# A routed expert layer on one core: slot table by narrow products on chip, rows fetched one expert ahead

## The chip, the core and the metric

The kernel runs on one core of one Trainium2 chip. A core has a matrix engine (TensorE, PE in the profile, with its weight loads as PEld), a vector engine (VectorE, DVE), a scalar engine (ScalarE, ACT), GpSimd (POOL) and a queue engine (SyncE, SP) that here only issues transfers. Each follows its own list of instructions and waits on semaphores; 16 DMA engines move data between HBM and the on-chip memories. The metric is the device time of one execution in microseconds.

## The reference, cut to what matters

One step of a two-layer decoder on 320 token rows (256 of a prompt, 64 of samples), width 1024. Each layer is a token mixer and then a channel mixer. The second layer's channel mixer is a mixture of 8 SwiGLU experts of inner width 2816, of which each token takes two; the change lies there.

```python
def moe_swiglu(h, w_router, e_gate, e_up, e_down):
    probs = jax.nn.softmax(jnp.einsum('btd,de->bte', h, w_router).astype(jnp.float32), axis=-1)
    top_v, top_i = lax.top_k(probs, TOP_K)
    top_v = top_v / jnp.sum(top_v, -1, keepdims=True)
    combine = jnp.sum(jax.nn.one_hot(top_i, N_EXPERTS, dtype=jnp.float32) * top_v[..., None], axis=-2)
    y = jnp.zeros_like(h)
    for e in range(N_EXPERTS):
        y = y + combine[..., e:e + 1].astype(h.dtype) * swiglu(h, e_gate[e], e_up[e], e_down[e])
    return y
```

## The kernel before

All weights are float32 and come from HBM in chunks of 1 MB, 33 for each expert. ScalarE rounds a chunk to `w_hi` (`expert_hi`), VectorE writes what is left to `w_lo` (`expert_lo`), and each product is three matmuls (high by high, high by low, low by high). Raw chunks lie in a ring of four slots; three more are loaded early, so that seven chunks are on chip before the experts begin. SP asks for the next chunk of a slot as soon as `w_lo` of the old one is written. `w_hi` and `w_lo` have three slots (`SPL`).

An expert has 128 slots, each for one token that chose it. `posm` is a token's place in its expert, and `G[token, expert, slot]` is 1 where the place is the slot; `mark_slots(p)` makes it for two experts. The gathered rows are held transposed as `xg_hi` and `xg_lo`, for a pair of experts p at a time:

- pair 0 is made by `fill(rd, 0, f)`: four groups of matmuls of `tok_hi` and `tok_lo` (the 320 token rows) with `G`, then `gathered` on ScalarE (`xg_hi`) and VectorE (`xg_lo`);
- experts 2 to 7 are fetched by row: GpSimd's indirect transfer brings an expert's 128 rows from `h_rows` in HBM into `xrow` and PE turns them. This is done two experts ahead: at expert e for expert e + 2, e = 0 to 5.

For these fetches GpSimd writes `h_rows` as the high parts and then adds the low parts by accumulating transfers (L713 to L719), scatters token numbers by `place` to a table `slot_tokens` in HBM with six indirect transfers (L723), and reads the table back (L726). `slot_places` on VectorE computes `place`.

At the end of an expert, `scatter` multiplies its weighted output with `GT`, the slot-by-token matrix. `GT` and the slot's weight `wslot` come from `token_map` (L1438): three matmuls of `G` with `spread` (an identity beside the router's weights), two copies on ScalarE (L1903, L1905), and a reduction on VectorE (L2622).

The order of work on each engine is fixed by the code: `experts(rd)` exists once per engine, and its loops over experts e and column blocks b are written in step with one another. The loop over rounds repeats it when an expert has over 128 tokens. Between layer 1's mixer and the first expert matmul lies the router: `turn_tokens`, `places`, the choice on VectorE, and then the first `fill`.

Of the kernel before, what the change touches and what calls it, by code (L numbers as in the profile page):

```python
# [5 lines left out]
ALU = mybir.AluOpType  # L6
# [6 lines left out]
P = 128  # L13
# [13 lines left out]
def hybrid_trunk(nc, x_prompt, x_sample, state_hgrn, c_prompt, c_sample, w_ada, b_ada, w_in, w_out,  # L27
# [31 lines left out]
    MAX_ROUNDS = NT  # L59
# [116 lines left out]
    with ExitStack() as ctx:  # L176
# [82 lines left out]
        with ExitStack() as c2:  # L259
# [27 lines left out]
            spread = sb("spread", [P, NT, P + 2 * NE], F32R, c=c2)  # L287
# [4 lines left out]
            place = sb("place", [P, 2, NT], I32, c=c2)  # L292
# [14 lines left out]
        with ExitStack() as c5:  # L307
            xg0 = [sb("xg0_hi", [P, KD, 2 * P], F32R, c=c5), sb("xg0_lo", [P, KD, 2 * P], F32R, c=c5)]
            aT_hi = sb("aT_hi", [P, 4, P], F32R, c=c5)
            aT_lo = sb("aT_lo", [P, 4, P], F32R, c=c5)  # L310
            GT = sb("GT", [P, T], F32R, c=c5)
        xg_hi, xg_lo = ([a[i] for a in (xg0, xg1)] for i in range(2))
# [102 lines left out]
        rt_row = signal("rt_row")  # L415
        spread_ready = signal("spread_ready", 2)
        rt_sub = signal("rt_sub")
        rt_exp = signal("rt_exp")
        router_dve = signal("router_dve")
        CHOSEN, PLACED = range(2)  # L420
# [190 lines left out]
        def _(pool):  # L611
# [15 lines left out]
            for i, h in enumerate(LEVELS):  # L627
# [27 lines left out]
            link(pool.iota(token_id[:], pattern=[[P, NT]], base=0, channel_multiplier=1))  # L655
            link(pool.memset(no_token[:], 0))
            link(pool.memset(slot_token[:], 0))
            pool.dma_start(slot_tokens.rearrange("(p c) n -> p (c n)", p=P),
                           slot_token[:].rearrange("p r e -> p (r e)")).then_inc(token_io.sem, 16)
# [47 lines left out]
            pool.wait_ge(hp_ready.sem, hp_ready.at(DEPTH - 1, 7))  # L707
            for kk in range(KD):
# [3 lines left out]
            pool.wait_ge(h2_hi.sem, 2 * NT)  # L712
            pool.dma_start(h_rows[0:TP].rearrange("(t p) d -> p t d", p=P), tok_hi[:, 0:2, :].bitcast(F32)).then_inc(token_io.sem, 16)  # L713
            pool.dma_start(h_rows[TP:T], tok_hi[0:TS, 2, :].bitcast(F32)).then_inc(token_io.sem, 16)
            pool.wait_ge(token_io.sem, 16 * 3)
            pool.wait_ge(h2_lo.sem, 2 * NT)
            pool.dma_start(h_rows[0:TP].rearrange("(t p) d -> p t d", p=P), tok_lo[:].bitcast(F32),
                           accum_op=ALU.add).then_inc(token_io.sem, 16)
            pool.dma_start(h_rows[TP:T], tok_hi[TS:P, 2, :].bitcast(F32), accum_op=ALU.add).then_inc(token_io.sem, 16)  # L719
            pool.wait_ge(router_dve.sem, router_dve.at(0, PLACED))  # L720
# [4 lines left out]
            pool.wait_ge(token_io.sem, 16 * (5 + 2 * NT))  # L725
            pool.dma_start(slot_token[:].rearrange("p r e -> p (r e)"),  # L726
                           slot_tokens.rearrange("(c p) n -> p (c n)", p=P),
# [1976 lines left out]
```

## Time and profile before

| | |
|---|---|
| median of 3 runs | 1501.45 us (1497.73 to 1501.67) |
| the profiled execution's own time | 1502.26 us |
| its span, mean granted TensorE clock | 1500.5 us, 0.984 |
| PE, DVE, ACT, POOL busy | 96%, 78%, 61%, 5% of the span |
| DMA | 425.16 MB, 283 GB/s on average |
| router, first expert matmul | about 660 to 689 us, 689.5 us |

The profile is one execution. Times in its rows are microseconds from the span's start; a row with "x6" is six instructions put together; "[5.04 <-DVE w_lo L1957]" says that the engine stood idle 5.04 us before it and which instruction's end let it go on. A busy PE says little by itself, since matmuls overlap: where it is the limit, the distance between starts is what counts.

### The profile page before, as it was taken

To read this page: it belongs to the slowest core of one execution; us is meant where nothing else is said; L and a number is where in the kernel's file an instruction comes from. 1 tells how busy PE (TensorE), PEld (TensorE's weight loads), DVE (VectorE), ACT (ScalarE), POOL (GpSimd) and SP (SyncE) were. 2 spreads that over 40 slices of the span, in tenths; PEclk is the share of its full clock that TensorE was granted. 3 is DMA by queue.
4 is the path that set the end of the run, shared out by engine and by line. 5 is a ranking of instruction groups with operands and counts; after the bars stand their busy time and mean duration, and the time that the engine had idled before them with its cause. 6 is when DMAs were issued, how large, how long until landed. Compare 5 with 4: busy or idle time off the path is not lost.

```text
span 1500.5 us, 24670 instructions
## 1 busy us (share of the span) xinstructions
PE 1442.0 (96%) x9688; PEld 1261.6 (84%) x9688; DVE 1167.2 (78%) x1254; ACT 908.1 (61%) x867; POOL 73.7 (5%) x107
## 2 busy tenths in 40 slices
PE   5999999999999999998899999999999999999995
PEld 4899889999998999867688888888888888888884
DVE  1556886665668667858789889898898898988988
ACT  1646455333334665645677777776767767777774
POOL 3000000000000100013100000000000000000000
PEclk9999999999999999998999999999999999999998
DMA  9994296634544634568999999999999999999997
GB/s 332 354 331 152 85 340 228 228 135 169 166 143 170 204 128 156 172 225 151 333 381 363 352 377 348 360 369 344 372 351 352 381 344 364 359 345 365 353 377 275
DMA packets 221191, 425.16 MB, mean 283 GB/s; under 512 B 8399, under 2 KB 80265, under 8 KB 221078
## 3 DMA queue, kind: packets, MB, share of 16 engines
q1 hardware_dynamic: 215670, 405.46, 77.2%
q0 software_dynamic: 5408, 18.13, 3.9%
q8 instruction: 79, 1.29, 0.4%
q14 instruction: 34, 0.28, 0.0%
HBM read 414.10 MB, written 9.45 MB: 282 GB/s over the span
## 4 chain that ended last, share of the span: by engine, by line
PE 74%; DVE 8%; DMA 4%; ACT 3%; issue 2%; DVEq 0%; ACTq 0%
PE bank L831 14%; PE bank L833 14%; PE bank L832 14%; PE bank L834 7%; PE bank L835 7%; PE bank L836 7%; DVE w_lo L1957 2%; DMA raw_ring<-in_e_up_dram 2%; DMA raw_ring<-in_e_down_dram 1%; PE bank L980 1%; PE bank L1399 1%; ACT w_hi L1643 1%; PE bank L853 1%; ACT w_hi L1555 1%; DVE w_lo L1948 1%
## 5 line engine op out<-in xcount | busy, mean ns | idle before, releaser
L1957 DVE TENSOR_TENSOR w_lo<-raw_ring,w_hi 128x2048 fp32r<-128x2048 f32 x261 | 597.4, 2290 | 86.3 <-ACT w_hi L1643 85.0
L1643 ACT ACTIVATE w_hi<-raw_ring 128x2048 fp32r<-128x2048 f32 x262 | 502.9, 1920 | 222.8 <-PE bank L833 185.1
L831 PE MATMUL bank<-w_hi,xg_hi 128*128 128x512 f32 (+1 forms) x768 | 293.0, 381 | 3.9 <-DVE xg_lo L2495 2.7
L833 PE MATMUL bank<-w_hi,xg_lo 128*128 128x512 f32 (+1 forms) x768 | 287.7, 375 | 0.0
L832 PE MATMUL bank<-w_lo,xg_hi 128*128 128x512 f32 (+1 forms) x768 | 287.1, 374 | 0.0
L834 PE MATMUL bank<-act_hi,w_hi 128*128 128x320 f32 x720 | 227.8, 316 | 6.5 <-DVE act_lo L2012 6.0
L835 PE MATMUL bank<-act_lo,w_hi 128*128 128x320 f32 x720 | 223.6, 311 | 0.0
L836 PE MATMUL bank<-act_hi,w_lo 128*128 128x320 f32 x720 | 223.6, 310 | 0.0
L1948 DVE TENSOR_TENSOR w_lo<-raw_ring,w_hi 128x2048 fp32r<-128x2048 f32 x65 | 148.5, 2287 | 66.0 <-ACT w_hi L1555 65.9
L831 PEld LDWEIGHTS bank<-w_hi,xg_hi 128*128 128x128 f32 x768 | 144.6, 188 | 29.0 <-DVE xg_lo L2495 3.3
L833 PEld LDWEIGHTS bank<-w_hi,xg_lo 128*128 128x128 f32 x768 | 144.4, 188 | 27.7
L832 PEld LDWEIGHTS bank<-w_lo,xg_hi 128*128 128x128 f32 x768 | 144.8, 188 | 23.6
L1555 ACT ACTIVATE w_hi<-raw_ring 128x2048 fp32r<-128x2048 f32 x65 | 123.9, 1906 | 55.4 <-PE bank L836 54.3
L834 PEld LDWEIGHTS bank<-act_hi,w_hi 128*128 128x128 f32 x720 | 136.3, 189 | 16.2 <-issue 7.1
L831 PE MATMUL bank<-w_hi,aT_hi 128*128 128x512 f32 x352 | 139.7, 397 | 5.1 <-DVE w_lo L1957 5.0
L833 PE MATMUL bank<-w_hi,aT_lo 128*128 128x512 f32 x352 | 138.4, 393 | 0.0
L832 PE MATMUL bank<-w_lo,aT_hi 128*128 128x512 f32 x352 | 138.2, 393 | 0.0
L835 PEld LDWEIGHTS bank<-act_lo,w_hi 128*128 128x128 f32 x720 | 136.4, 189 | 0.2
L836 PEld LDWEIGHTS bank<-act_hi,w_lo 128*128 128x128 f32 x720 | 136.2, 189 | 0.0
L831 PEld LDWEIGHTS bank<-w_hi,aT_hi 128*128 128x128 f32 x352 | 66.6, 189 | 19.9 <-DVE w_lo L1957 5.9
L833 PEld LDWEIGHTS bank<-w_hi,aT_lo 128*128 128x128 f32 x352 | 66.6, 189 | 14.6
L832 PEld LDWEIGHTS bank<-w_lo,aT_hi 128*128 128x128 f32 x352 | 66.7, 189 | 13.3
(406 smaller groups left out, 1866.3 us busy)
## 6 DMA issues: line engine op xcount, KB each, us to landing
raw_ring<-in_e_up_dram SPq DMA_DIRECT2D x89, 1024.0 KB, 5.3
raw_ring<-in_e_gate_dram SPq DMA_DIRECT2D x88, 1024.0 KB, 5.6
raw_ring<-in_e_down_dram SPq DMA_DIRECT2D x88, 1024.0 KB, 5.5
raw_ring<-in_w_ada_dram SPq DMA_DIRECT2D x24, 1024.0 KB, 8.2
raw_ring<-in_w_in_dram SPq DMA_DIRECT2D x24, 1024.0 KB, 7.0
raw_ring<-in_w_ff_gate_dram SPq DMA_DIRECT2D x11, 1024.0 KB, 5.3
raw_ring<-in_w_ff_up_dram SPq DMA_DIRECT2D x11, 1024.0 KB, 5.2
raw_ring<-in_w_ff_down_dram SPq DMA_DIRECT2D x11, 1024.0 KB, 4.8
```

Source lines behind the costliest of these rows:

```text
L831: pe.matmul(out, xh, wh, start=start, stop=False)
L832: pe.matmul(out, xh, wl, start=False, stop=False)
L833: return pe.matmul(out, xl, wh, start=False, stop=stop)
L834: pe.matmul(out, wh, xh, start=start, stop=False)
L835: pe.matmul(out, wh, xl, start=False, stop=False)
L836: return pe.matmul(out, wl, xh, start=False, stop=stop)
L853: last = pe.matmul(b[32 * g:32 * g + 32, 0:P], cT[:, KD // 2 * half + kk, :], w[:, kk, g * P:(g + 1) * P], start=(half == 0 and kk == 0), ...
L980: last = pe.matmul(score_rows(i, t)[:, h, :], Z[:, h, t0:t0 + n], Z[:, h, t0:t0 + n], start=True, stop=True)
L1555: act.activation(w_hi[:, i % SPL, :], slot, ACT.Copy).then_inc(hi_ready.sem, 1)
L1643: act.activation(w_hi[:, (NSPLIT + i) % SPL, :], moe_raw(i % NR), ACT.Copy).then_inc(hi_ready.sem, 1)
L1948: dve.tensor_tensor(w_lo[:, i % SPL, :], raw_slot(landed["w", i][0]), w_hi[:, i % SPL, :].bitcast(F32), ALU.subtract).then_inc(lo_ready.se ...
L1957: dve.tensor_tensor(w_lo[:, r, :], moe_raw(i % NR), w_hi[:, r, :].bitcast(F32), ALU.subtract).then_inc(lo_ready.sem, 1)
```

## The change

Nothing of the token numbers goes through HBM any more. `slot_cols` holds for each token its number (two columns) and its router weights (16 columns). `slot_map` multiplies it once, during expert 0, with `G` of all eight experts: 24 matmuls of 18 columns, whose result is the token number and the weight of each slot. VectorE copies the numbers as integers (`slot_ids`, for the fetches) and as floats (`slot_id`), and makes `wslot` of all experts in one reduction (`slots_known`). `GT` is then made for each expert by comparing `token_iota` (0 to 319) with the slot's token (`slot_rows`). `h_rows` is stored plainly: GpSimd adds high and low part on chip (prompt rows), VectorE copies the sample rows out of the banks (`sample_rows`). Rows are fetched and turned one expert ahead, at e = 1 to 6. `slot_places`, `token_map`, the scatters and the table's load are gone. The update of `xT` on GpSimd stands behind the stores.

```diff
@@ GpSimd, behind the mixer
+            for i, (half, t) in enumerate(H2):
+                cols = slice(512 * half, 512 * half + 512)
+                if t < 2:
+                    dst = h_prompt[:, t, cols]
+                    pool.wait_ge(h2_lo.sem, i + 1)
+                    link(pool.tensor_tensor(dst, tok_hi[:, t, cols].bitcast(F32), tok_lo[:, t, cols].bitcast(F32), ALU.add))
+                else:
+                    dst = h_sample[TS * half:TS * half + TS, :]
+                    pool.wait_ge(h_copied.sem, half + 1)
...
+            link(pool.iota(token_id[:], pattern=[[P, NT]], base=0, channel_multiplier=1,
+                           allow_small_or_imprecise_dtypes=True))
+            pool.iota(token_iota[:], pattern=[[1, T]], base=0, channel_multiplier=0,
+                      allow_small_or_imprecise_dtypes=True).then_inc(consts.sem, 1)
             for kk in range(KD):
                 last = pool.tensor_scalar(xT[:, kk, :], xT[:, kk, :], lnA[:, DEPTH - 1, kk:kk + 1],
                                           lnA[:, DEPTH - 1, KD + kk:KD + kk + 1], ALU.mult, ALU.add)
             last.then_inc(x_ready.sem, 1)
-            pool.wait_ge(h2_hi.sem, 2 * NT)
-            pool.dma_start(h_rows[0:TP].rearrange("(t p) d -> p t d", p=P), tok_hi[:, 0:2, :].bitcast(F32)).then_inc(token_io.sem, 16)
...
-            for j in range(2):
-                for t, _, n in VTILES:
-                    pool.indirect_dma_start(slot_tokens, bass.IndirectOffsetOnAxis(ap=place[0:n, j, t:t + 1], axis=0),
-                                            token_id[0:n, t:t + 1], None).then_inc(token_io.sem, 16)
...
@@ TensorE
             def fill(rd, p, f):
...
                     if f % 2 == 0:
                         pe.wait_ge(h2_lo.sem, NT * (f // 2 + 1))
+                        pe.wait_ge(h_copied.sem, f // 2 + 1)
...
+            def slot_map(rd):
+                pe.wait_ge(cols_ready.sem, 2)
+                pe.wait_ge(G_ready.sem, G_ready.at(rd, 1))
+                for e in range(NE):
+                    for t, t0, n in VTILES:
+                        last = pe.matmul(bank[0][:, MW * e:MW * (e + 1)], G[0:n, t, e, :], slot_cols[0:n, t, :],
+                                         start=(t == 0), stop=(t == NT - 1))
+                last.then_inc(map_mm.sem, 1)
...
-                    more = e < NE - 2
+                    more = 0 < e < NE - 1
...
                         if b in (3, 4) and more:
-                            fill(rd, e // 2 + 1, 2 * (e % 2) + b - 3)
+                            fill(rd, (e + 1) // 2, 2 * ((e + 1) % 2) + b - 3)
+                        if b == 3 and e == 0:
+                            slot_map(rd)
...
-                        if b == 2:
-                            token_map(rd, e)
@@ ScalarE, ahead of the experts
-            act.activation(spread[:, 0:2, 0:P], ident[:].unsqueeze(1).to_broadcast([P, 2, P]), ACT.Copy)
-            act.activation(spread[0:TS, 2, P - TS:P], ident[0:TS, 0:TS], ACT.Copy).then_inc(spread_ready.sem, 1)
+            act.wait_ge(consts.sem, 4 + DEPTH)
+            act.activation(slot_cols[:, :, 0:2], token_id[:].unsqueeze(2).to_broadcast([P, NT, 2]), ACT.Copy).then_inc(cols_ready.sem, 1)
@@ VectorE
+            def sample_rows(half):
+                rows = slice(TS * half, TS * half + TS)
+                dve.tensor_copy(h_sample[rows, :], bank[1 + (NT * half + 2) % 4][rows, :]).then_inc(h_copied.sem, 1)
             tokens_low(3)
+            sample_rows(0)
             tokens_low(4)
             tokens_low(5)
+            sample_rows(1)
...
-            slot_places()
+            def slots_known(rd):
...
+                dve.wait_ge(map_mm.sem, map_mm.at(rd))
+                dve.tensor_copy(slot_ids[:], table[:, :, 0])
+                link(dve.tensor_copy(slot_id[:], table[:, :, 0]))
+                dve.tensor_reduce(wslot[:], weights, AX.X, ALU.add).then_inc(wsl_ready.sem, 1)
+            def slot_rows(rd, e):
+                if e:
+                    dve.wait_ge(sc_mm.sem, sc_mm.at(rd, KD * e - 1))
+                dve.tensor_scalar(GT[:], token_iota[:], slot_id[:, e:e + 1], None, ALU.is_equal).then_inc(GT_ready.sem, 1)
```

How the instructions stand on three engines. On GpSimd, between the last constant (`before`) and the loop over rounds, before:

```order
L704 AFFINE_SELECT before<-ones 128x128 [waits st_out1,st_out2,st_out0,st_out3,cv_out,sp_out]
L709 TENSOR_SCALAR xT<-xT,lnA 128x320 [waits hp_ready,hs_ready]
L709 TENSOR_SCALAR xT<-xT,lnA 128x320 x7
L713 DMA h_rows<-tok_hi 128x2x1024 [waits h2_hi]
L714 DMA h_rows<-tok_hi 64x1024
L717 DMA h_rows<-tok_lo 128x2x1024 [waits h2_lo,token_io]
L719 DMA h_rows<-tok_hi 64x1024
L723 DMA slot_tokens<-token_id,place 3072x1 [waits router_dve]
L723 DMA slot_tokens<-token_id,place 3072x1 x5
L726 DMA slot_token<-slot_tokens 128x24x1 [waits token_io]
```

and now (`accT` is the memory in which the rows to be stored are put together):

```order
L709 TENSOR_TENSOR accT<-tok_hi,tok_lo 128x512 [waits h2_lo,hp_ready,hs_ready]
L714 DMA h_rows<-accT 128x512 [waits pool_link]
L709 TENSOR_TENSOR accT<-tok_hi,tok_lo 128x512 [waits h2_lo]
L714 DMA h_rows<-accT 128x512 [waits pool_link]
L716 DMA h_rows<-accT 64x512 [waits h_copied]
L709 TENSOR_TENSOR accT<-tok_hi,tok_lo 128x512 [waits h2_lo]
L714 DMA h_rows<-accT 128x512 [waits pool_link]
L709 TENSOR_TENSOR accT<-tok_hi,tok_lo 128x512 [waits h2_lo]
L714 DMA h_rows<-accT 128x512 [waits pool_link]
L716 DMA h_rows<-accT 64x512 [waits h_copied]
L717 IOTA token_id 128x3
L719 IOTA token_iota 128x320 [waits pool_link]
```

Four additions on GpSimd stand where only transfers stood, the two iotas come behind all of them, and the eight `xT` instructions moved from ahead of the stores to behind the iotas.

On ScalarE, at the step from the router to the first gathered rows, before:

```order
L1606 ACTIVATE tok_hi<-bank 128x512 [waits h2_T] x2
L1819 ACTIVATE spread<-ident 128x2x128
L1820 ACTIVATE spread<-ident 64x64
L1916 TENSOR_LOAD rounds_i [waits rounds_ready]
...
L1828 ACT_TABLE_LOAD
L1828 ACTIVATE xg_hi<-bank 128x512 [waits gx_mm]
```

and now:

```order
L1596 ACTIVATE tok_hi<-bank 128x512 [waits h2_T] x2
L1810 ACTIVATE slot_cols<-token_id 128x3x2 [waits consts]
L1899 TENSOR_LOAD rounds_i [waits rounds_ready]
...
L1818 ACT_TABLE_LOAD
L1818 ACTIVATE xg_hi<-bank 128x512 [waits gx_mm]
```

What was two copies without a wait is one small copy that waits for GpSimd's second iota (`consts`), ahead of the table load and of the first gathered rows.

On VectorE, from the third low part of the token rows to the first `w_lo` of the experts, now (before, neither COPY stood there, and eleven instructions of `slot_places` stood ahead of the MEMSET):

```order
L2398 TENSOR_TENSOR tok_lo<-bank,tok_hi 128x512 [waits h2_hi]
L2445 COPY accT<-bank 64x512
L2398 TENSOR_TENSOR tok_lo<-bank,tok_hi 128x512 [waits h2_hi]
L2398 TENSOR_TENSOR tok_hi<-bank,tok_hi 64x512 [waits h2_hi]
L2445 COPY accT<-bank 64x512
L2452 TENSOR_TENSOR lg<-lg,red 128x24
...
L2458 TENSOR_TENSOR slot_cols<-lg,slot_cols 128x3x8 [waits dve_link]
L2635 MEMSET fmv 128x12
```

## Rows read from the trace of the kernel before

**Rows 1.** Windows: start:end, length, each engine's busy time (count), clock, DMA share, GB/s.

```profile
716.00:720.00 4.00, 0.45 (x3) 0.03 (x1) 0.86 (x1) 1.91 (x1) 0.33 (x1) 0.97 1.01 374
720.00:724.00 4.00, 2.51 (x6) 2.03 (x7) 4.00 (x9) 1.91 (x1) 0.19 (x1) 0.50 1.14 223
...
820.00:920.00 100.00, 100.00 (x483) 83.50 (x482) 90.05 (x62) 72.61 (x53) 0.95 (x1) 1.00 1.01 363
```

**Rows 2.** Timeline of PE in expert 0: start, length, instruction, idle time before.

```profile
715.84 0.39 PE L832 MATMUL bank<-w_lo,aT_hi 128*128 128x512 f32 x1
716.07 0.39 PE L833 MATMUL bank<-w_hi,aT_lo 128*128 128x512 f32 x1
721.49 0.79 PE L831 MATMUL bank<-w_hi,aT_hi 128*128 128x512 f32 x1 [5.04 <-DVE w_lo L1957]
...
726.68 0.60 PE L1399 MATMUL bank<-ident,aa 128*128 128x128 f32 x4
...
736.11 0.50 PE L831 MATMUL bank<-w_hi,xg_hi 128*128 128x512 f32 x1 [0.56 <-DVE w_lo L1957]
```

**Rows 3.** Timeline of ScalarE: table load, last `xg_hi`, the chunk behind the stall.

```profile
679.90 1.28 ACT L1828 ACT_TABLE_LOAD   x1
...
687.24 0.60 ACT L1828 ACTIVATE xg_hi<-bank 128x512 fp32r<-128x512 f32 x1 [0.59 <-PE bank L1361]
...
717.20 1.91 ACT L1643 ACTIVATE w_hi<-raw_ring 128x2048 fp32r<-128x2048 f32 x1 [5.66 <-DMA raw_ring<-in_e_down_dram]
```

**Rows 4.** DMA, 690 to 720 us: 40 slices' GB/s; issues, median us to landing.

```profile
GB/s 202 197 218 213 202 229 191 200 388 306 167 208 148 175 188 107 38 104 77 22 87 333 426 405 339 241 109 22 38 55 57 55 49 41 137 355 341 396 410 401
...
raw_ring<-in_e_gate_dram SPq DMA_DIRECT2D x2, 1024.0 KB, 18.5
slot_tokens<-token_id,place POOLq DMA_INDIRECT x6, 12.8
```

**Rows 5.** The chain that ended last: token map and turn, us each.

```profile
739.12 0.41 PE bank L1438 x3
...
745.22 0.44 PE bank L1399 x4
```

**Rows 6.** Timeline of VectorE from the router to the first `xg_lo`.

```profile
671.15 0.52 DVE L2425 TENSOR_TENSOR lg<-lg,red 128x24 f32<-128x24 f32 x1
...
681.20 0.18 DVE L2462 TENSOR_TENSOR lg<-lg,red 128x24 f32<-128x24 f32 x1
...
682.59 0.17 DVE L2474 TENSOR_SCALAR cmp<-col_iota 128x8 f32<-128x8 f32 x1
...
685.84 2.29 DVE L1957 TENSOR_TENSOR w_lo<-ahead_sil,w_hi 128x2048 fp32r<-128x2048 f32 x1 [0.95 <-issue]
688.16 1.89 DVE L2495 TENSOR_TENSOR xg_lo<-bank,xg_hi 128x512 fp32r<-128x512 f32 x3
```

**Rows 7.** Timeline of GpSimd: `xT`, first store, last scatter, the table's load.

```profile
666.89 4.75 POOL L709 TENSOR_SCALAR xT<-xT,lnA 128x320 f32<-128x320 f32 x8 [12.29 <-ACT hf L1622]
679.74 0.75 POOL L713 DMA_DIRECT2D h_rows<-tok_hi  x1 [8.09 <-ACT tok_hi L1606]
...
701.34 0.91 POOL L723 DMA_INDIRECT slot_tokens<-token_id,place  x1 [0.31 <-issue]
714.85 1.48 POOL L726 DMA_DIRECT2D slot_token<-slot_tokens  x1 [12.60 <-DMA slot_tokens<-token_id,place]
```

**Rows 8.** The only GpSimd addition of 128x512: shortest, median, longest ns.

```profile
L756 POOL TENSOR_TENSOR xtok<-xtok,ln_rows x2: 1262/1486/1709, 1492.2 to 1493.5; 128x512 f32<-128x512 f32 x2
```

**Rows 9.** Timeline of PE: expert 0's first chunk begins.

```profile
689.50 0.50 PE L831 MATMUL bank<-w_hi,xg_hi 128*128 128x512 f32 x1 [2.30 <-DVE xg_lo L2495]
```

**Rows 10.** Groups of VectorE, 640 to 1500 us: busy, mean ns, idle before.

```profile
L1957 DVE TENSOR_TENSOR w_lo<-raw_ring,w_hi 128x2048 fp32r<-128x2048 f32 x261 | 597.4, 2290 | 86.3 <-ACT w_hi L1643 85.0
...
L2454 DVE TENSOR_SCALAR G<-col_iota,lg 128x128 fp32r<-128x128 f32 x30 | 6.3, 284 | 0.1
...
L2622 DVE TENSOR_REDUCE wslot<-bank 128x1 f32<-128x6 f32 x8 | 1.3, 156 | 0.0
```

More of the change, by code:

```diff
@@ L1380, in gate_up @@
                         pe.wait_ge(ea_ready.sem, ea_ready.at(rd, n - 2))
-                if (kind, b) == ("gate", 0) and e % 2 == 0:
-                    pe.wait_ge(xg_lo_ready.sem, xg_lo_ready.at(rd, NF * (e // 2) + NF // 2 * (part + 1) - 1))
+                if (kind, b) == ("gate", 0) and e == 0:
+                    pe.wait_ge(xg_lo_ready.sem, xg_lo_ready.at(rd, NF // 2 * (part + 1) - 1))
+                if (kind, b) == ("gate", 0) and e > 1:
+                    pe.wait_ge(xg_lo_ready.sem, xg_lo_ready.at(rd, 2 * e + part))
                 out = bank[(1 if kind == "gate" else 3) + b % 2][:, 0:EB[b][1]]
@@ L1427, in last_down @@
                     last.then_inc(*((w_used.sem, 1) if half else (y_half.sem, 1)))
-            def token_map(rd, e):
-                if e:
-                    pe.wait_ge(sc_read.sem, sc_read.at(rd, KD * e - 1))
-                if e == 0:
-                    pe.wait_ge(spread_ready.sem, 2)
-                if e == 2:
-                    pe.wait_ge(G_ready.sem, G_ready.at(rd, 1))
-                for t, t0, n in VTILES:
-                    last = pe.matmul(bank[0][:, MW * t + P - n:MW * (t + 1)], G[0:n, t, e, :], spread[0:n, t, P - n:MW],
-                                     start=True, stop=True)
-                last.then_inc(GT_mm.sem, 1)
+            def slot_map(rd):
[6 more added lines that the diff above has]
+                last.then_inc(map_mm.sem, 1)
             def scatter(rd, e, m):
@@ L1871, in experts @@
                 for e in range(NE):
-                    more = e < NE - 2
+                    more = 0 < e < NE - 1
                     used(rd, e, "gate", 0, 0)
@@ L2486, in _ @@
-            slot_places()
+            link(dve.tensor_copy(slot_cols[:, :, 2:2 + NE], comb))
+            dve.tensor_tensor(slot_cols[:, :, 2 + NE:MW], comb, slot_cols[:, :, 2:2 + NE].bitcast(F32),
+                              ALU.subtract).then_inc(cols_ready.sem, 1)
+            def slots_known(rd):
+                table = bank[0][:, 0:MW * NE].rearrange("p (e c) -> p e c", c=MW)
+                weights = (bank[0][:, 2:2 + (MW + 1) * NE].rearrange("p (e c) -> p e c", c=MW + 1)[:, :, 0:2 * NE]
+                           .rearrange("p e (g n) -> p e g n", n=NE)[:, :, :, 0])
+                dve.wait_ge(map_mm.sem, map_mm.at(rd))
+                dve.tensor_copy(slot_ids[:], table[:, :, 0])
+                link(dve.tensor_copy(slot_id[:], table[:, :, 0]))
+                dve.tensor_reduce(wslot[:], weights, AX.X, ALU.add).then_inc(wsl_ready.sem, 1)
@@ L2572, in experts @@
                 for e in range(NE):
-                    more = e < NE - 2
+                    more = 0 < e < NE - 1
                     used(rd, e, "gate", 0, 0)
@@ L2610, in experts @@
                             mark_slots(b + 1)
+                        if e == 0 and b == 3:
+                            slots_known(rd)
+                            slot_rows(rd, 0)
                         if e == 4 and b == 1:
@@ L2619, in experts @@
                             used(rd, e, "up", b, 1)
[L2620 to L2624 removed]
+                        if b == 2 and e:
+                            slot_rows(rd, e)
                         if e == NE - 1 and b == 4:
```

127 lines of the change are left out of this document (42 added, 85 removed).

## The prediction

> **What bounds the kernel now.** I read the windows first. In the middle of the experts PE is busy for the whole of its 100 us at a clock of 1.00, VectorE for 90 and ScalarE for 73 [rows 1]. There the distance between the matmuls' starts is the limit, and only work taken off PE itself saves time. Expert 0 is different. From 716 to 720 us PE works for 0.45 us out of 4, and in the next window its granted clock has fallen from 0.97 to 0.50 of full speed [rows 1], that is from the 2.4 GHz level to the 1.2 GHz level. PE's timeline shows the cause one step back. The matmul that should have followed the one at 716.07 starts at 721.49 and was waiting for a `w_lo` [rows 2]. That `w_lo` waited for ScalarE's `w_hi`, which waited 5.66 us for a chunk of `e_down` to land [rows 3]. So the experts begin with a late weight transfer, although seven chunks were loaded ahead.
>
> Why it is late is in the DMA view. In the stretch from 690 to 720 us, two chunks of the next expert weights took a median of 18.5 us to land, and each of the six scatters 12.8 us. Between 710.2 and 715.5 us (the 28th to the 34th slice, 0.75 us each) the whole core moved 22 to 57 GB/s [rows 4]. The rate is back at 355 GB/s in the slice from 716 us. GpSimd's timeline ties that to the slot table. The last scatter is issued at 701.34, and the table's load follows at 714.85, after a wait of 12.60 us for the scatters [rows 7]. The low rate ends with the scatters.
>
> **The change, part by part.**
>
> *The stall.* The scatters, the table's load and the accumulating stores go. What it cost PE: the distance from 716.07 to 721.49 is 5.42 us where 0.23 us is usual (715.84 to 716.07), so 5.19 us. Then one chunk, twelve matmuls, took from 721.49 to 726.68 us, 5.19 us at half clock where 12 x 0.23 = 2.76 us would do, so 2.43 us. A later wait of 0.56 us for `w_lo`, at 736.11, is its tail [rows 2]. Together 8.2 us. I take all of it. Without the scatters, the chunks are asked for at the rate at which PE uses them, about one in 2.76 us, and a rate of 355 to 410 GB/s [rows 4] brings 1 MB in 2.6 to 3.0 us, with seven chunks in hand.
>
> *The token maps.* Eight maps of 0.41 us on the path go, 3.3 us. The 24 matmuls of 18 columns come. No row has that shape. Above, the four transposes of a turn take 0.44 us, 0.11 us each [rows 5], which makes 24 x 0.11 = 2.6 us, and these stream 128 columns. Below, taking off the time of 110 columns at 0.23 us per 512, 0.05 us, leaves 0.06 us each, 1.4 us. The change here is from -1.9 to -0.7 us. I take -0.7, since the transposes load just such 128-column weights as `G`. It waits for no one: the last `mark_slots` stands a whole block b earlier in VectorE's list.
>
> *Vector work per expert.* Comparing 320 columns replaces a reduction of 0.16 us. `mark_slots` takes 0.28 us for 128 columns, so the comparison costs between 0.28 and 2.5 x 0.28 = 0.71 us, at most 0.55 us more per expert [rows 10]. VectorE stood idle 86.3 us in front of its 261 `w_lo`, waiting for ScalarE [rows 10], which covers it. Were that cover gone it would cost 8 x 0.55 = 4.4 us. ScalarE loses two copies per expert and is not the bound. The turned rows of experts 2 to 7 only move by one expert. They were and remain twelve groups of transposes, and a fetch is still asked for a whole expert ahead.
>
> *The start.* This is where the change adds a wait on the path. PE's first expert matmul starts at 689.50, released by `xg_lo` [rows 9]. Behind the router, VectorE loses `slot_places`: from 682.59 to the 0.95 us ahead of 685.84 [rows 6], 2.3 us. It gains two copies of the form of an `xg_lo`, 0.63 us each [rows 6]. Taken alone that would make it 1.0 us earlier. But the first `xg_hi` on ScalarE now stands behind `slot_cols`, and that behind all of GpSimd's stores. Queued there are the table load and all four `xg_hi`, for which VectorE and PE wait.
>
> GpSimd can go on when VectorE has made the first `sample_rows`. The three low parts end at 681.2, so the first of them at 679.9; with the copy it is 680.5. To this I add 0.7 us for the router: the subtraction at 671.15 took 0.52 us where its like at 681.20 took 0.18 [rows 6], and it ended at 671.67, when GpSimd's `xT` block ended (666.89 + 4.75 = 671.64) [rows 7]. Now an addition of 1.26 to 1.71 us [rows 8] can start at about 670.8 in the same place, as soon as the second low part is there, and lasts 0.5 to 0.9 us past that end.
>
> The Trainium skill's page "SBUF — State Buffer", section "SBUF: two separate sides", speaks against this part of the change: GpSimd and VectorE lock a shared pair of ports for a whole instruction, and the loser stands still, if VectorE's instruction has two inputs in SBUF. The two ends above agree with that rule; by it every addition on GpSimd may hold up VectorE, and a `w_lo` an addition, which is the first rival below.
>
> From 681.2, GpSimd has four stores of 0.75 us [rows 7], two additions of 1.49 [rows 8] and the iotas, for which I take 0.7 (the 128x320 `xT` instructions took 4.75 / 8 = 0.59 us each [rows 7]). It ends at 687.9. ScalarE's small copy (0.2), the table load (1.28), two `xg_hi` (0.6 each) [rows 3] and one `xg_lo` (0.63) come to 691.2, 1.7 us later than now. The lower bound, without the router's 0.7 and with the shorter addition, is +0.5. The upper one is the rival's, +6.4. I take +1.7.
>
> **Sum**, against the profiled execution's own 1502.26 us: -8.2 - 0.7 + 1.7 = -7.2, 1495.1 us. That execution is 0.8 us above the median of the runs. I predict 1495.0.
>
> **The rivals.**
>
> *Additions and `w_lo` hold each other up.* If the first `w_lo` (2.29 us [rows 6]) begins just ahead of GpSimd's last addition and holds it, ScalarE's copy comes 2.3 us later and the start is at +4.0. PE then idles over 4 us between the last `fill` and the first chunk. It kept its clock over 2.30 us [rows 9] and lost it in the stall of 5.04 us, so a slow chunk of 2.4 us may follow: +6.4. The time is 1502.26 - 8.9 + 4.0 to 6.4, 1497.4 to 1499.8. For it: the blocked subtraction. Against it: the last addition should begin near 684, and the first `w_lo` near 685. It is what the Trainium skill's rule of the shared ports, named above, would make of this place.
>
> *The change does not do what it says.* The stall is not the scatters' but a shortage of rate, and the chunks of expert 0 stay late. Then 1502.26 - 0.7 + 1.7 = 1503.3. Against it: 22 to 57 GB/s is no shortage of rate, and from 716 us the core moves 341 GB/s and more [rows 4].
>
> *Slower: ScalarE waits so long for GpSimd that it eats all of the gain.* The point is a loss of 8.9 us at the start, of which 2.4 is the slow chunk, so the copy must come 4.8 us after 687.9. With additions of 1.71, stores of 1.48 as the table's load took [rows 7], and the lock of 2.29 us it comes 2 x 0.22 + 4 x 0.73 + 2.29 = 5.7 us late: 1503.2. Beyond 0.3%, at 1506, a further 3 us would be needed, as from a router held up more than once.
>
> **How the numbers follow.** About 0.3%, 4.5 us, is what a measurement of this kernel can tell from no change, so faster means below 1497. Forecast 0.75, with a range of its own from 1491.9 (map -1.9, start +0.5, and the 0.8 by which the profiled execution stands above the median) to 1497; mutual lock 0.12; stall stays 0.08; slower mechanism 0.05. The range 1491.5 to 1499.8 holds the first two and leaves out 0.13. Faster 0.75. The same 0.21: the lock, the stall that stays, and a little of the last. Slower 0.04.
>
> **What would show it.** Right: no wait over 1 us of PE for `w_lo` in expert 0 and a clock of 1.00 from the first chunk to its end; weight loads there landing in 3 to 7 us instead of 10 to 20, and no stretch below 100 GB/s; 24 matmuls near 0.11 us and no L1438; the first expert matmul near 691, released by an `xg_lo` behind ScalarE, with `slot_cols` at about 688 behind the second iota; the steady windows unchanged. The subtraction in the router ends when GpSimd's second addition does. Wrong: late chunks with no scatter in flight, a first matmul after 693, or a fall of the clock behind the 24 small matmuls, which would take another 2.4 us.

## The result: slower, and where the profile after loses it

The changed kernel took 1511.24 us in the median of 5 runs (1508.61 to 1512.32), the kernel before 1501.26 us on the same chip. The ratio is 1.0072, with a 95% interval of 1.0058 to 1.0086: slower by some 10 us, where I had predicted 1495.0. Its profiled execution took 1508.8 us with a span of 1506.9.

The stall is gone. The windows that had 0.45 and 2.51 us of PE's work in 4 us [rows 1] are full now, and the scatters' low rate [rows 4] has gone too. First the windows of the changed kernel (columns as in the group of before), then its DMA view from 690 to 720 us.

```profile
692.00:694.00 2.00, 2.00 (x6) 1.60 (x5) 2.00 (x2) 0.46 (x1) 2.00 (x2) 0.50 0.00 0
...
716.00:720.00 4.00, 4.00 (x19) 3.21 (x17) 4.00 (x9) 3.10 (x2) 0.00 (x0) 1.00 1.00 342
720.00:724.00 4.00, 4.00 (x21) 3.26 (x20) 4.00 (x3) 2.88 (x3) 0.00 (x0) 1.00 0.86 279
...
746.00:748.00 2.00, 2.00 (x6) 1.56 (x6) 0.14 (x1) 0.00 (x0) 0.00 (x0) 0.57 1.03 401
...
820.00:920.00 100.00, 100.00 (x476) 82.30 (x474) 89.25 (x59) 71.96 (x50) 0.95 (x1) 1.00 1.00 358
```

```profile
GB/s 0 0 0 0 0 0 142 218 399 407 333 380 426 431 186 333 421 421 273 330 401 393 98 0 0 0 22 0 0 85 183 401 404 341 120 328 382 401 303 363
...
raw_ring<-in_e_gate_dram SPq DMA_DIRECT2D x2, 1024.0 KB, 5.1
```

The zeros in the rate are no stall: chunks land in 5.1 us, and PE waits for none. The loss stands in the last window, where nothing seems wrong: PE busy for the whole 100 us, clock 1.00, but 476 matmuls where there were 483 [rows 1]. The distance between matmuls has grown. In each of these matmuls a tile of `xg` or `aT` is loaded into TensorE first (the stationary operand), and 512 columns of weights are streamed past it. PE's timeline shows the growth in the same chunk of `down` of expert 4, as the first and the last of twelve matmuls; first before, then after:

```profile
1134.41 0.39 PE L831 MATMUL bank<-w_hi,aT_hi 128*128 128x512 f32 x1
...
1136.90 0.39 PE L833 MATMUL bank<-w_hi,aT_lo 128*128 128x512 f32 x1
```

```profile
1135.02 0.39 PE L821 MATMUL bank<-w_hi,aT_hi 128*128 128x512 f32 x1
...
1137.60 0.40 PE L823 MATMUL bank<-w_hi,aT_lo 128*128 128x512 f32 x1
```

Eleven distances take 2.49 us before, 226 ns each, and 2.58 after, 235 ns each. The durations, 0.39 and 0.40, say nothing, since ends are modelled; the starts do. There are some 3000 such matmuls, so each ns on all of them is worth about 3 us. The mean distance between starts, over all pairs of neighbours of 512 columns and one kind (without those over 0.30 us, which are waits or half clock), is after 234 ns for every kind, and before 228 for `aT` and for `xg` of experts 0, 1, 4 and 5 (buffer `xg0`), but 233 for `xg` of experts 2, 3, 6 and 7 (`xg1`). Same instruction, same data type, other buffer: that pointed at addresses.

The declarations of the change, which the diff further up leaves out, move them:

```diff
         w_rt = sb("w_rt", [P, KD, NE])
-        slot_token = sb("slot_token", [P, MAX_ROUNDS, NE], I32)
-        no_token = sb("no_token", [P, NE], I32)
-        token_id = sb("token_id", [P, NT], I32)
```

Smaller losses stand in the rows around the start and the slot map. PE's timeline of the changed kernel:

```profile
690.57 0.50 PE L821 MATMUL bank<-w_hi,xg_hi 128*128 128x512 f32 x1 [3.41 <-DVE xg_lo L2484]
...
692.38 0.63 PE L821 MATMUL bank<-w_hi,xg_hi 128*128 128x512 f32 x1
692.81 0.63 PE L822 MATMUL bank<-w_lo,xg_hi 128*128 128x512 f32 x1
...
741.71 4.15 PE L1427 MATMUL bank<-slot_cols,G 128*128 128x18 f32 x24
745.79 0.50 PE L821 MATMUL bank<-w_hi,xg_hi 128*128 128x512 f32 x1
...
746.84 0.63 PE L821 MATMUL bank<-w_hi,xg_hi 128*128 128x512 f32 x1
747.27 0.63 PE L822 MATMUL bank<-w_lo,xg_hi 128*128 128x512 f32 x1
```

Twice the distance is 0.43 us for some eight matmuls, at the 1.2 GHz level (0.50 and 0.57 in the windows above): behind 3.41 us of idling, and behind the 24 small matmuls, during which PE was never idle. They took 4.08 us until the next large one started, 0.17 each.

### The profile page after: what moved, and what is told of

Read it like the earlier page. It is cut to its first block, busy times and chain, and to the rows that moved or that the text cites. A ratio compares the mean times of both kernels' runs of the same rounds, so it can differ in the third digit from the quotient of the medians.

```text
span 1506.9 us, 24617 instructions
## 1 busy us (share of the span) xinstructions
PE 1450.8 (96%) x9688; PEld 1261.9 (84%) x9688; DVE 1171.0 (78%) x1248; ACT 904.3 (60%) x850; POOL 69.1 (5%) x102
## 4 chain that ended last, share of the span: by engine, by line
PE 78%; DVE 6%; ACT 3%; issue 2%; DMA 1%; POOL 0%; DVEq 0%; ACTq 0%; POOLq 0%
PE bank L821 16%; PE bank L823 16%; PE bank L822 16%; PE bank L824 7%; PE bank L826 7%; PE bank L825 7%; PE bank L970 1%; PE bank L1391 1%; DVE w_lo L1940 1%; PE bank L843 1%; ACT w_hi L1545 1%; DMA raw_ring<-in_e_down_dram 1%; DVE w_lo L1931 1%; DMA ff_spare<-in_w_ada_dram 1%; PE bank L1446 1%
## 5 line engine op out<-in xcount | busy, mean ns | idle before, releaser
L823 PE MATMUL bank<-w_hi,xg_lo 128*128 128x512 f32 (+1 forms) x768 | 290.8, 379 | 0.0
L822 PE MATMUL bank<-w_lo,xg_hi 128*128 128x512 f32 (+1 forms) x768 | 290.4, 378 | 0.0
L824 PE MATMUL bank<-act_hi,w_hi 128*128 128x320 f32 x720 | 227.0, 315 | 7.0 <-DVE act_lo L1995 6.5
```

The costliest lines, as they stand in the source:

```text
L822: pe.matmul(out, xh, wl, start=False, stop=False)
L823: return pe.matmul(out, xl, wh, start=False, stop=stop)
L824: pe.matmul(out, wh, xh, start=start, stop=False)
```

## Experiments

The table gives, for each kernel, how far `xg0`, `xg1` and `aT` start from `w_hi` in bytes modulo 256, the mean distance between matmul starts for each, and the ratio to the kernel before with its interval. "base" is what was edited. e8, e9, e10 and e12 have the distances of e7 and its spacing, 227.0 to 228.5 ns.

| run | base | distance xg0, xg1, aT | ns xg0, xg1, aT | ratio |
|---|---|---|---|---|
| before | | 0, 160, 0 | 228.3, 233.3, 228.0 | 1 |
| after | | 96, 96, 96 | 234.2, 234.1, 234.3 | 1.0072 (1.0058 to 1.0086) |
| e1_change_alone | after | 0, 32, 0 | 228.3, 233.1, 227.3 | 0.9975 (0.9964 to 0.9985) |
| e2_all_on_64 | after | 128, 128, 128 | 232.6, 232.5, 232.4 | 1.0007 (0.9996 to 1.0018) |
| e3_before_off_64 | before | 32, 224, 32 | 232.9, 233.0, 233.2 | 1.0050 (1.0035 to 1.0064) |
| e4_before_on_64 | before | 0, 192, 0 | 228.3, 229.3, 227.6 | 0.9979 (0.9964 to 0.9993) |
| e5_weights_moved | after | 128, 128, 128 | 232.5, 232.5, 232.4 | one run, 1504.31 us |
| e6_three_offsets | after | 64, 128, 192 | 233.2, 232.5, 230.0 | one run, 1500.09 us |
| e7_all_on_128 | after | 0, 0, 0 | 228.2, 228.5, 227.1 | 0.9954 (0.9938 to 0.9971) |
| e11_before_on_128 | before | 0, 0, 0 | 228.4, 228.4, 227.5 | 0.9983 (0.9971 to 0.9995) |
| e13_distance_0_of_512 | e12 | 0, 0, 0 | 228.3, 228.6, 227.0 | 0.9929 (0.9916 to 0.9942) |
| e14_w_lo_moved | after | 0 to w_hi, 128 to w_lo | 232.1, 232.0, 232.0 | one run, 1498.07 us |
| e15_weights_to_xg | after | 0, 0, 0 | 228.3, 228.5, 227.1 | 0.9953 (0.9939 to 0.9967) |

**Addresses or the change itself.** The edits are paddings:

```diff
+        pad_a = sb("pad_a", [P, 40])                  # e1: 160 bytes; e2, e3: 8 words
         act_hi = sb("act_hi", [P, KD, T], F32R, c=mixer)
...
+                pad_x = sb("pad_x", [P, 8], c=c4)     # e1, e3, e4
                 xg1 = [sb("xg1_hi", [P, KD, 2 * P], F32R, c=c4), sb("xg1_lo", [P, KD, 2 * P], F32R, c=c4)]
```

> The changed kernel with 160 bytes of padding ahead of act_hi and 32 ahead of xg1_hi, so that each stationary operand of the experts' matmuls (xg, aT, y) starts at the same offset within 128 bytes as in the kernel before; nothing else differs from the changed kernel. Theory A (the removed tables moved these operands from a multiple of 64 bytes to 32 bytes past one, and a matmul of 512 columns then follows the one ahead every 234 ns instead of 227): experts 0, 1, 4 and 5 go back to a median of 227 ns, the aT matmuls in all experts too, some 14 us come back (132 x 8 x 6.4 ns for aT, 240 x 4 x 5.9 ns for xg0, 240 x 4 x 1.6 ns for xg1): 1497 us, range 1494 to 1500. Rival B (the slower spacing comes from what the change does: GT written by VectorE, the fetches one expert ahead, or the DMA's new rhythm; addresses don't matter): 234 ns everywhere, 1511 us.

Measured: 1498.53 against 1502.73 us, and the two speeds of before come back. The change alone, at the distances of before (but `xg1` at 32 instead of 160, which is as slow), is 4.2 us faster by the medians and 3.8 by the ratio; the shift of its tiles cost the rest. By the table it is 1056 x 7.0 ns for `aT`, 960 x 5.9 for `xg0` and 960 x 1.0 for `xg1`, 14.0 us; the ratios differ by 0.0097, 14.6 us.

> The changed kernel with 32 bytes of padding ahead of act_hi alone: all of xg0, xg1, aT, y start at a multiple of 64 bytes (in the kernel before, xg1 did not). Theory A: a median of 227 ns in all eight experts, some 4 us less than with the addresses of before (240 x 4 x 4.5 ns): 1493 us, range 1489 to 1497. If the weights' DMA, whose share is 1.00 in the steady windows, sets the pace as soon as TensorE is faster, the spacing falls but PE waits for w_lo and the time stays near 1497. Rival B: 1511 us.

Measured: 1503.53 us. My rule of 64 bytes fell: all operands on a multiple of 64, and every matmul at 232.5 ns.

> The kernel before, with 32 bytes of padding ahead of act_hi and 32 ahead of xg1_hi: all stationary operands of the experts start 32 bytes past a multiple of 64, as in the changed kernel, and nothing else changes. Theory A: 234 ns in all experts, and 1501.3 + 14 = 1515 us (1511 to 1517, the lower end if part of it hides in the stall of expert 0). Rival B: 1501 us.

Measured: 1509.49 against 1502.73 us. The kernel before becomes slow by a padding alone, so nothing that the change does is needed. By the table 9.6 us were due; 7.5 came by the ratio.

> The kernel before, with 32 bytes of padding ahead of xg1_hi alone: now every stationary operand of the experts starts at a multiple of 64. Theory A: experts 2, 3, 6 and 7 fall from 232 to 228 ns a matmul, 240 x 4 x 4.5 ns = 4 us: 1497 us (1494 to 1500). Rival B: 1501 us. If the weights' DMA is the bound of the steady experts, no gain: 1501 us with fewer back-to-back matmuls and more waits.

Measured: 1499.69 against 1502.73 us, 3.2 us less by the ratio, and 229.3 ns instead of 233.3 in the four experts.

**By which rule.** All offsets that had been fast were 128 beyond a multiple of 256, and so were the weights'. That left the offset itself or the distance.

```diff
+        pad_w = sb("pad_w", [P, 32])                  # e5: 128 bytes; e15: 24 words
         w_hi = sb("w_hi", [P, SPL, SLOT], F32R)
+        pad_w = sb("pad_w", [P, 32])                  # e14, here instead
         w_lo = sb("w_lo", [P, SPL, SLOT], F32R)
```

with 32 bytes ahead of `act_hi` in e5 and e14, 160 in e7 and e15, 224 in e6 (there also 64 ahead of `xg1_hi` and 128 ahead of `aT_hi`).

> The changed kernel with 128 bytes of padding ahead of w_hi and 32 ahead of act_hi: xg0, xg1, aT and y start at 128 beyond a multiple of 256 bytes (as xg0 and aT do in the kernel before), and w_hi and w_lo, which stream past them, start at a multiple of 256 instead of 128 beyond one. Theory A1 (the stationary operand's own address sets the spacing; 128 beyond a multiple of 256 is good, 0, 32, 96, 160 and 224 are not): a median of 227 ns in all experts. Theory A2 (the distance of the stationary operand from the streamed one, modulo 256, sets it; the distance here is 128, as in the run with all operands on 64 bytes): means of 232 ns everywhere.

Measured: 232.5 ns everywhere. The stationary operands stood at the offset 128, where `xg0` and `aT` are fast in the kernel before; the weights had moved instead, with the tiles declared between. The same chunk of expert 4, twelve matmuls in 2.56 us:

```profile
1130.96 0.39 PE L823 MATMUL bank<-w_hi,aT_hi 128*128 128x512 f32 x1
...
1133.52 0.40 PE L825 MATMUL bank<-w_hi,aT_lo 128*128 128x512 f32 x1
```

> The changed kernel with three paddings: xg0 starts 192 bytes beyond a multiple of 256, xg1 at a multiple of 256, aT 64 beyond one. Theory A1: each instruction's own operand decides: the matmuls with xg1 (experts 2, 3, 6, 7) have a mean of 232 ns as in the run with all on 64, those with aT about 228 to 229 as xg1 had with the offset 64, and xg0 (experts 0, 1, 4, 5) shows what an offset of 192 gives. Rival C (not the operand's own address but something else that moved with it, such as y, G or xrow): the three kinds don't part along these lines.

Measured: three kinds, three speeds in one execution. `xg1` at 128 is 232.5 as expected; `aT` at 192 is 230.0, above the 229.3 of `xg1` there; 64 gives 233.2. Each kind goes by its own distance.

> The changed kernel with xg0, xg1, aT and y at the offset within 256 bytes that the change gave them (224, which is 32 beyond a multiple of 64), and w_hi and w_lo moved by 96 bytes to the same offset. Theory A2 (the distance alone counts): 227 to 228.5 ns everywhere, ratio 0.9954 as with all on 128. Theory A3 (an operand 32 bytes beyond a multiple of 64 is slow whatever the distance): 231 ns or more, ratio 1.003 to 1.007.

Measured: 1495.64 against 1503.90 us, ratio 0.9953. This is the tightest of these runs: `xg` and `aT` keep the offset 224 that the change gave them, and with the weights at 224 too they are fast. The chunk of expert 4, 2.49 us again:

```profile
1126.77 0.39 PE L823 MATMUL bank<-w_hi,aT_hi 128*128 128x512 f32 x1
...
1129.26 0.39 PE L825 MATMUL bank<-w_hi,aT_lo 128*128 128x512 f32 x1
```

> The changed kernel with all stationary operands and w_hi as in the kernel all on 128, and w_lo alone 128 bytes further: against w_hi the distance is a multiple of 256, against w_lo 128 beyond one. Theory A2: only distances that meet count. If a matmul is held up by the operand that is loaded while it streams, then of the three matmuls of a kind the interval that begins with the w_lo matmul grows from 228 to about 232 to 237 ns and the two that begin with w_hi stay at 227 to 228: a mean of some 230. If the pair of one and the same matmul counted, it would be the same interval; if the distance to neither mattered (theory A1), all stay at 228.

Measured: 232 ns on average. The intervals that begin with `w_lo` are 232.0 and 231.2 (`xg`, `aT`), but those that begin with `w_hi` grew as well, to between 230.9 and 233.1. So one badly placed stream of three spoils all three; my expectation that each pair counts for itself fell, and why is open.

> The changed kernel with 160 bytes of padding ahead of act_hi: xg0, xg1, aT and y all start 128 bytes beyond a multiple of 256, where in the kernel before xg0 and aT lie; w_hi and w_lo stay. Theory A (either form): mean spacing of 228 ns in all eight experts; against the run with the addresses of before, experts 2, 3, 6 and 7 gain 5 ns on each of 240 matmuls, 4.8 us: 0.9975 x 1502 - 5 = 1493.5 us, ratio to before 0.994 (0.992 to 0.9965). If the weights' DMA sets the pace instead: no gain, 0.9975.

Measured: 1493.89 against 1501.82 us, ratio 0.9954, inside the expected range; by the ratios it gains 3.2 us on e1, not 4.8. In its window from 820 to 920 there are 487 matmuls:

```profile
820.00:920.00 100.00, 100.00 (x487) 83.88 (x486) 91.01 (x62) 73.24 (x52) 0.95 (x1) 1.00 1.01 365
```

> The kernel before with 96 bytes of padding ahead of xg1_hi: all its stationary operands now lie a multiple of 256 bytes from the streamed weights. Theory A2: experts 2, 3, 6 and 7 fall from 233.3 to 228.5 ns a matmul, 240 x 4 x 4.8 ns = 4.6 us: ratio 0.997 (0.9955 to 0.998). With the kernel all on 128 (0.9954) this also gives the change's effect where all addresses are good: if the stall of 8.2 us in expert 0 still costs in full, 0.997 against 0.9954 is 2.4 us; if the weights' DMA bounds this kernel, ratio near 1.

Measured: 1498.46 against 1501.08 us, 2.6 us less by the ratio where 4.6 were expected. With e7 this is the change's own worth where all addresses are good: 0.9983 against 0.9954, 4.4 us. In these two kernels a middle expert (from one scatter's start to the next) takes 96.99 and 96.34 us: the token map with what stands around it costs 0.65 us, not 0.41. The stall is there, but smaller than in the trace that I predicted from: PE's six waits for `w_lo` in expert 0 of e11 come to 4.0 us (5.6 in that trace, 5.3 in e3, 5.9 in e4), and behind the first the clock fell, some 1.5 us more. Three of the six, then the window behind the first:

```profile
715.42 0.50 PE L832 MATMUL bank<-w_hi,aT_hi 128*128 128x512 f32 x1 [1.98 <-DVE w_lo L1958]
...
724.19 0.50 PE L832 MATMUL bank<-w_hi,xg_hi 128*128 128x512 f32 x1 [0.50 <-DVE w_lo L1958]
...
727.90 0.50 PE L832 MATMUL bank<-w_hi,xg_hi 128*128 128x512 f32 x1 [0.70 <-DVE w_lo L1958]
```

```profile
716.00:720.00 4.00, 4.00 (x11) 2.79 (x10) 2.13 (x1) 2.74 (x2) 0.00 (x0) 0.60 1.14 313
```

**The falls of the clock.** On top of e7, e8 moves GpSimd's two iotas ahead of its additions, e9 splits the slot map, e10 does both.

```diff
             pool.wait_ge(hp_ready.sem, hp_ready.at(DEPTH - 1, 7))
+            link(pool.iota(token_id[:], ...))         # e8, e10: both iotas, from behind the stores
             for i, (half, t) in enumerate(H2):
...
-                for e in range(NE):
+                for e in (2 * q, 2 * q + 1):          # e9, e10: slot_map(rd, q), q = 0 to 3, each
                     for t, t0, n in VTILES:           # behind one of gate 0, gate 1, up 0, up 1 of b = 3
```

> The kernel all on 128 (ratio to before 0.9954) with GpSimd's two iotas ahead of its additions, and nothing else: ScalarE's slot_cols waits for nothing and xg_hi follows the fills. Theory D: PE's idle time ahead of the first expert matmul falls from 3.8 us to some 2.6, no stretch at half clock behind it (8 matmuls at 0.43 us instead of 0.23, 1.6 us), and the first expert starts 1.2 us earlier as counted from the last fill: 2.8 us at most, ratio 0.9935 to 0.995; the fall of the clock near 747 stays. Rival E (time given back at the start is lost again to the weights' DMA): less than 1 us.

> The kernel all on 128 with the 24 small matmuls in four groups of six, each behind a large piece, and nothing else. Theory D: the clock stays at 1.00 from 740 to 760 (0.72 from 744 to 750 in the other kernels with the change), and 1.6 us of half clock plus a few tenths go: ratio 0.994 to 0.9945; the fall near 692 stays. Rival E: the clock stays up, but less than 0.5 us is left of it at the end.

> The kernel all on 128, with two edits more: GpSimd's two iotas stand ahead of its additions and stores, so that ScalarE's slot_cols waits for nothing; and the 24 small matmuls of the slot map stand in four groups of six, one behind each of four large pieces, instead of in one row. Theory D (the two falls of TensorE's clock, behind the idle 3.4 us at the start and behind the 4.1 us of small matmuls, cost 1.5 and 1.6 us, the late start 1.1): no stretch at half clock near 692 or 747, the first expert matmul near 689.2 instead of 690.6, and 3 to 4 us less than the kernel all on 128. Rival E (the weights' DMA, not TensorE, sets when the last expert ends, so that time given back at the start is lost again later): the falls go, but less than 1 us comes back.

Measured: 0.9954 (0.9936 to 0.9972), 0.9941 (0.9921 to 0.9961), 0.9937 (0.9918 to 0.9957). The map in four groups keeps the clock up, and each group takes 0.94 us, 3.8 in all. PE of e10, and its window from 740 to 760:

```profile
740.48 1.01 PE L1429 MATMUL bank<-slot_cols,G 128*128 128x18 f32 x6
741.42 0.50 PE L822 MATMUL bank<-w_hi,xg_hi 128*128 128x512 f32 x1
```

```profile
740.00:760.00 20.00, 20.00 (x97) 16.84 (x96) 15.11 (x12) 11.49 (x7) 3.14 (x1) 1.00 0.95 339
```

The iotas took the idle time ahead of the first chunk from 3.78 us in e7 to 1.57 in e8, where the clock stayed at 1.00. In e10, e12 and e13, which keep that edit, it is 2.64, 2.60 and 2.64 us; the clock stayed up in e10 and fell in the other two, so the iotas shorten the idling but don't keep the clock up by themselves. PE of e13, and its window from 692 to 696:

```profile
691.17 0.50 PE L823 MATMUL bank<-w_hi,xg_hi 128*128 128x512 f32 x1 [2.64 <-DVE xg_lo L2494]
```

```profile
692.00:696.00 4.00, 4.00 (x12) 3.14 (x11) 4.00 (x3) 0.35 (x1) 4.00 (x2) 0.57 0.20 22
```

The kernel before is not free of this fall either: padded, in e3 and e11, PE idled 3.34 and 3.65 us ahead of the first chunk and the clock fell. The medians don't tell e8 from e7 (1493.80 and 1493.89, on two chips), and the intervals of all four overlap. Shown in the profile is that the map in groups keeps the clock up and that the iotas shorten the idling; that either pays at the end is not.

**A late chunk in the last expert.** In the kernels with the change up to here PE waits for `w_lo` near the end: 2.2 to 2.9 us from 1380 us on (2.9 in e1), 0.6 in the kernel before. GpSimd, ScalarE and PE of e7:

```profile
1418.33 0.58 POOL L740 DMA_DIRECT2D ln_rows<-in_ln_w_dram  x1 [0.30 <-POOL ln_rows L739]
...
1429.64 1.92 ACT L1634 ACTIVATE w_hi<-raw_ring 128x2048 fp32r<-128x2048 f32 x1 [2.66 <-DMA raw_ring<-in_e_down_dram]
...
1433.94 0.50 PE L822 MATMUL bank<-w_hi,aT_hi 128*128 128x512 f32 x1 [1.24 <-DVE w_lo L1941]
```

```diff
-            pool.wait_ge(GT_ready.sem, rounds * NE)
+            pool.wait_ge(map_mm.sem, rounds)
             link(pool.tensor_tensor(ln_rows[:, 0, 0:1], eps[:, 0:1], eps[:, 1:2], ALU.add))
```

> The kernel with iotas first and map in four (ratio 0.9937), and GpSimd's load of ln_rows (two times 128 rows of 4 KB) waits for the slot map instead of for the last expert's slot rows, so that it is issued behind the last fetch near 1245 instead of near 1417. Theory F (this load makes a weights' chunk of the last expert late; PE waits 1.4 and 1.0 us for w_lo near 1431 and 1436): both waits go, 2 us less, ratio 0.9915 to 0.993, unless the chunk beside the load is late at the new place too, where PE would wait near 1250. Rival G (the late chunk comes from elsewhere, as the last weights of expert 6 and 7 are asked for late): the waits near 1431 stay, 0.9937.

Measured: 1491.33 against 1501.08 us, ratio 0.9932 (0.9914 to 0.9951), which beats both kernels clearly and e10 by less than can be told. But the wait only moved with the load:

```profile
1247.27 0.60 POOL L740 DMA_DIRECT2D ln_rows<-in_ln_w_dram  x1 [0.30 <-POOL ln_rows L739]
...
1257.21 1.91 ACT L1642 ACTIVATE w_hi<-raw_ring 128x2048 fp32r<-128x2048 f32 x1 [3.98 <-DMA raw_ring<-in_e_up_dram]
...
1261.50 0.38 PE L822 MATMUL bank<-w_hi,xg_hi 128*128 128x256 f32 x1 [1.49 <-DVE w_lo L1949]
```

The load is the cause, since the late chunk follows it, and 1 MB beside the weights costs about 2 us at either place. The kernel before issues the same load at 1424.58 and loses 0.6 us to it; why it gets off so lightly was not tried.

> The kernel with iotas first, map in four and ln_rows early (ratio 0.9932), with 256 bytes of padding ahead of xg0_hi: xg0 and aT now lie a multiple of 512 bytes from the streamed weights, xg1 stays 256 beyond such a multiple, where all fast operands lay so far. If the rule goes by 256 bytes: all experts stay at 228.5 (xg) and 227 ns (aT), ratio 0.9932. If it goes by 512: xg0 (experts 0, 1, 4, 5) and aT change, to some 233 ns (14 us slower in all) or, where two multiples of 512 are better still, below 226.

Measured: nothing changed in the spacing of the matmuls, so the rule goes by 256, not by 512. In this profiled execution ScalarE waited 47.1 us for chunks between 760 and 1500 us, and PE was busy only 97.90 us of the window from 1200 to 1300, in which the load of `ln_rows` also lies. The weights' DMA, at a share of 1.01 there, may be what limits next, but that is not shown: the execution is the longest of its five, and the same waits came to 24.4 us in e12 and 31.6 in e7.

## Why the prediction was wrong, by its steps

**The step that failed** is the one sentence that the steady windows would be unchanged. Their matmuls follow each other at 234 ns instead of 228 (233 for `xg1`), worth some 14 us. I had worked with 0.23 us for a matmul throughout and taken it for a property of the instruction. The trace of before already held two values, 228 and 233, by buffer, and the rows that I chose could not show it. None of my rivals had this mechanism. The change's declarations stood before me too, and I read them as bookkeeping: addresses had no term in my sum. Slower had a chance of 0.04, for another reason.

**The stall: right.** It went, with the late chunks and the low rate. Its size was from one execution: 8.2 us there, waits and slow chunk together, against some 5.5 us in e11. No run took the scatters away alone; what is shown is that the stall goes with the change's removal of scatters, table load and accumulating stores.

**The token maps: both halves too small.** The maps cost 0.65 us an expert where I took 0.41, so 5.2 us left instead of 3.3. The 24 small matmuls cost 0.17 us each where I took 0.11, 4.08 us instead of 2.6, and the fall of the clock that I had named as a sign of being wrong came, 1.6 us instead of 2.4. The net was 0.5 us lost, not 0.7 gained.

**Vector work: right.** The comparison takes 0.38 us, and PE waited for no `GT`.

**The start: near, partly by luck, and wrong behind it.** The first expert matmul came at 690.57, predicted 691.2. But the router itself began 1.17 us earlier in this execution. ScalarE's copy of the router's logits, first before, then after:

```profile
668.34 0.43 ACT L1807 ACTIVATE lgT<-bank 8x320 f32<-8x320 f32 x1 [0.58 <-PE bank L1304]
```

```profile
667.17 0.43 ACT L1797 ACTIVATE lgT<-bank 8x320 f32<-8x320 f32 x1 [0.58 <-PE bank L1294]
```

From there to the first expert matmul it is 21.17 us before and 23.39 after, so the start cost 2.2 us where I had 1.7. (It is 20.4 to 21.2 us in the four traces without the change, 22.7 to 23.7 in the changed ones with the iotas at their old place.) ScalarE, and GpSimd ahead of it:

```profile
686.25 0.21 ACT L1810 ACTIVATE slot_cols<-token_id 128x6 fp32r<-128x6 f32 x1 [7.39 <-POOL token_iota L719]
687.30 1.28 ACT L1818 ACT_TABLE_LOAD   x1 [0.84 <-issue]
```

```profile
669.75 1.26 POOL L709 TENSOR_TENSOR accT<-tok_hi,tok_lo 128x512 f32<-128x512 f32 x1
...
682.90 1.29 POOL L709 TENSOR_TENSOR accT<-tok_hi,tok_lo 128x512 f32<-128x512 f32 x1
...
685.82 0.40 POOL L719 IOTA token_iota<- 128x320 f32 x1
686.21 10.51 POOL L722 TENSOR_SCALAR xT<-xT,lnA 128x320 f32<-128x320 f32 x8
```

The wait of ScalarE for the iota is there. It ended 1.7 us earlier than I had put it, 1.17 of that because of the early router, the rest because stores took 0.55 to 0.58 us and additions 1.26 to 1.29. From there to the first matmul it took 4.3 us where I had 3.3, most of the difference being the 0.84 us ahead of the table load, which had no term. What I had kept for a rival, the lost clock, came at 3.41 us of idling already and cost 1.5 us. Two small instructions on VectorE, the router's subtraction and a later multiplication of the same shape, end when the additions do:

```profile
669.99 1.06 DVE L2408 TENSOR_TENSOR lg<-lg,red 128x24 f32<-128x24 f32 x1
...
682.73 1.51 DVE L2456 TENSOR_TENSOR lg<-lg,red 128x24 f32<-128x24 f32 x1
```

671.05 against 671.01, and 684.24 against 684.19. With that the trace agrees with the Trainium skill's page "SBUF — State Buffer", section "SBUF: two separate sides", which lets GpSimd and a VectorE instruction with two inputs in SBUF exclude each other for a whole instruction. The 10.51 us of the `xT` block, 4.75 before [rows 7], lie beside `w_lo`.

**Left out:** the late chunk beside `ln_rows`, some 2.3 us more than before.

**The sum.** With the addresses nearly as before, the change measured -3.8 us by the ratio (e1; -5.4 to -2.3 by the interval) where I had -7.2. The addresses took 14.6 us, which turned that into the 10.8 us (1.0072) by which the changed kernel was slower. The terms that I mis-sized or left out, from their rows: -1.9 (maps), +1.5 (small matmuls), +1.6 and +1.5 (clock), +0.5 (start), +2.3 (`ln_rows`), together +5.5, which would make -1.7, outside the interval. The terms come from single executions, and the fall of the clock at the start came in e3 and e11 without the change too; without its 1.5 us the sum is -3.2. A smaller stall, as in e11, would move it the other way again. How the terms add up in the median stays open.

## What to carry to other kernels

When a declaration goes or comes, compare the addresses of what TensorE reads before and after, and look at the distance between matmul starts, not at busy time: here up to 7 ns a matmul outweighed everything that the change was made for. For matmuls like these, put the stationary tiles at a multiple of 256 bytes from the streamed ones; in the kernel before this alone gave 0.17% (e11), in the changed one 1.2% (1.0072 against 0.9954). And test a change with the layout held still; otherwise its own effect is mixed with the layout's.

## What the runs showed of the hardware that I had not expected

The distance between the starts of matmuls of 512 columns (128x128 stationary, fp32r, clock 1.00) went with the distance of the two operands' addresses modulo 256 bytes: 227 to 228.6 ns at 0, 229.3 to 230.0 at 192, 232.4 to 232.6 at 128, 232.9 to 233.3 at 32, 64, 160 and 224, 234.1 to 234.3 at 96. Neither operand's own offset mattered (e5, e15). All this holds where `w_hi` and `w_lo` lie alike; with `w_lo` alone moved by 128 bytes (e14), the distances that begin with `w_hi` grew too, to 232 ns on average. The Trainium skill's page "TensorE: Matmul & The Clock Gate", section "Back-to-back issue gap", says that in a stream of weight loads and matmuls both set the spacing; a spacing that depends on where the loaded operand lies, as here at 227 to 234 ns, is in keeping with that. Its figure for sustained matmuls of 512 columns, about 131 ns, is not what these runs measured. The runs show the dependence, not the circuit behind it.

TensorE's clock fell from the 2.4 to the 1.2 GHz level behind 4.08 us of 18-column matmuls in which PE was never idle, and did not when groups of six stood between large ones. Behind idling it was no matter of the length alone: it stayed up after 2.64 us in e10, and fell after the same 2.64 us in e13 (0.57 from 692 to 696 us), after 2.60 in e12 (0.78 from 688 to 692) and after a wait of 1.98 us in e11 (0.60 from 716 to 720).
